# Norm statistics with one token per partition, and the first two weight units after a norm interleaved

**Trace summary.** One profiled execution on the slowest core, in us unless ns is written; L12 is line 12 of the kernel. 1 busy time (PEld: TensorE's weight loads), 2 busy tenths in 40 slices (PEclk: granted clock), 3 DMA queues, 4 the chain that ended last, 5 costly groups with the idle time before them and its releaser, 6 DMA issues.

```text
span 2422.6 us, 42109 instructions
## 1 busy us (share of the span) xinstructions
PE 2287.4 (94%) x14440; PEld 2074.1 (86%) x14440; DVE 1936.8 (80%) x2704; ACT 1523.5 (63%) x2073; POOL 51.4 (2%) x101
## 2 busy tenths in 40 slices
PE   7999999999999988899978799999999999999997
PEld 7889999898999987899978688888888888888886
DVE  6676799768679977777668688888888898989897
ACT  5666555666655555444452377777777777877775
POOL 0000010000001100011000000000000000000000
PEclk9999999999999998999989699999999999999999
DMA  6335587343458842368622299898989898989894
GB/s 231 140 122 191 208 304 268 137 141 122 157 200 302 296 156 70 122 248 307 243 89 103 85 356 359 340 369 321 378 315 380 319 375 311 384 316 379 313 380 173
DMA packets 90074, 606.38 MB, mean 250 GB/s; under 512 B 10000, under 2 KB 10128, under 8 KB 22544
## 3 DMA queue, kind: packets, MB, share of 16 engines
q1 hardware_dynamic: 76032, 554.51, 60.3%
q0 software_dynamic: 13968, 50.86, 6.2%
HBM read 604.29 MB, written 1.05 MB: 250 GB/s over the span
## 4 chain that ended last, share of the span: by engine, by line
PE 87%; DVE 6%; ACT 5%; issue 2%; DMA 0%; DVEq 0%; ACTq 0%; SPq 0%
PE bank L530 13%; PE bank L531 13%; PE bank L532 13%; PE bank L745 13%; PE bank L747 13%; PE bank L746 13%; PE bank L570 2%; ACT whi L834 2%; PE bank L754 1%; PE bank L806 1%; ACT work L895 1%; PE bank L791 1%; PE bank L702 1%; DVE wlo L1095 1%; DVE rows L1125 1%
## 5 line engine op out<-in xcount | busy, mean ns | idle before, releaser
L1095 DVE TENSOR_TENSOR wlo<-raw,whi 128x1024 fp32r<-128x1024 f32 x712 | 848.4, 1221 | 212.4 <-ACT whi L834 211.8
L834 ACT CAST whi<-raw 128x1024 fp32r<-128x1024 f32 x712 | 732.7, 1050 | 83.1 <-PE bank L747 53.4
L530 PE MATMUL bank<-nhi,whi 128*128 128x256 f32 x2048 | 603.5, 295 | 27.8 <-DVE nlo L1100 15.5
L531 PE MATMUL bank<-nhi,wlo 128*128 128x256 f32 x2048 | 591.0, 289 | 0.0
L532 PE MATMUL bank<-nlo,whi 128*128 128x256 f32 x2048 | 590.3, 288 | 0.0
L745 PE MATMUL bank<-whi,mhi 128*128 128x512 f32 x1344 | 529.8, 394 | 2.2 <-issue 2.2
L747 PE MATMUL bank<-whi,mlo 128*128 128x512 f32 x1344 | 524.4, 390 | 0.0
L746 PE MATMUL bank<-wlo,mhi 128*128 128x512 f32 x1344 | 523.5, 390 | 0.0
L530 PEld LDWEIGHTS bank<-nhi,whi 128*128 128x128 f32 x2048 | 403.6, 197 | 39.7 <-issue 36.3
L1095 DVE TENSOR_TENSOR wlo<-area,whi 128x1024 fp32r<-128x1024 f32 x336 | 391.1, 1219 | 26.9 <-ACT whi L834 26.9
L531 PEld LDWEIGHTS bank<-nhi,wlo 128*128 128x128 f32 x2048 | 405.3, 198 | 0.4
(11 more groups left out here) (255 smaller groups left out, 1866.2 us busy)
## 6 DMA issues: line engine op xcount, KB each, us to landing
raw<-weights SPq DMA_DIRECT2D x356, 1024.0 KB, 5.6
area<-weights SPq DMA_DIRECT2D x168, 1024.0 KB, 7.2
area<-ada POOLq DMA_DIRECT2D x96, 512.0 KB, 4.4
par<-params SPq DMA_DIRECT2D x1, 2754.0 KB, 16.5
h<-x_t SPq DMA_DIRECT2D x1, 1024.0 KB, 6.9
out_t<-area SPq DMA_DIRECT2D x1, 1024.0 KB, 3.9
cond<-cond_rows POOLq DMA_DIRECT2D x1, 512.0 KB, 4.7
par<-params SPq DMA_DIRECT2D x1, 105.0 KB, 6.7
```

Of the source, the lines that this page charges most:

```text
L530: mm(out, whi[:, slot, w], xh, start=start, stop=False, skip_group_check=True)
L531: mm(out, wlo[:, slot, w], xh, start=False, stop=False, skip_group_check=True)
L834: copy(whi[:, at.slot, :], src).then_inc(s["hi_ready"], 1)
L1095: TT(wlo[:, at.slot, :], at.source()[0], whi[:, at.slot, :].bitcast(F32), SUB).then_inc(s["lo_ready"], 1)
```

**Starting point.**

- median of 3 runs: 2425.28 us (2422.97 to 2425.38)
- the profiled execution: 2424.27 us, span 2422.6 us
- busy in the span: PE 94%, DVE 80%, ACT 63%, POOL 2%
- chain that ended last: PE 87%, DVE 6%, ACT 5%, issue 2%
- mean granted TensorE clock: 0.97 of full

**Reference program.**

```python
def rms_norm(x, w):
    xf = x.astype(jnp.float32)
    y = xf * lax.rsqrt(jnp.mean(xf * xf, axis=-1, keepdims=True) + RMS_EPS)
    return (y * w.astype(jnp.float32)).astype(x.dtype)

# first block, per layer
n = rms_norm(h, norm1_w[l]);  proj = n @ w_in[l];  h = h + mix @ w_out[l]
n = rms_norm(h, norm2_w[l]);  h = h + conv_ffn(n, ...)
# second block, per layer
h = rms_norm_2(x, mix_norm_g[l]) * (1.0 + scale_m) + shift_m
h = rms_norm_2(x, ffn_norm_g[l]) * (1.0 + scale_f) + shift_f
```

**Modification.** The sum's matmuls swap operands: squared tiles become the weights and 128 columns of ones the moving side, so that one token's sum stands in each partition, over all columns, for either half of the tokens. Root and reciprocal are taken on one column of each half. Two matmuls with the identity spread the result back over partitions, in PSUM, from where the scaling reads it. VectorE scales all eight tiles first and takes the eight rests behind them. TensorE runs the high halves of the first two units tile by tile together, and then the low halves of the one and of the other. The identity moves to the part of the parameters that is loaded first.

```diff
     add("ones", P)
     add("eps", 2)
+    add("ident", P)
...
+        root = sb("root", [P, 2])
+        inverse = sb("inverse", [P, 2])
...
+        def norm_bank(m):
+
+            return bank[1 if m == 2 * DEPTH + 1 else 0]
...
+            def up_two(at, other):
+
+
+                pe.wait_ge(s["lo_ready"], other.u + 1)
+                if other.cn >= 4:
+                    pe.wait_ge(s["psum_free"], other.n - 3)
+                for k in range(KB):
+                    w = slice(k * P, k * P + P)
+                    pe.wait_ge(s["nhi_ready"], KB * (fresh[0] - 1) + k + 1)
+                    for a in (at, other):
+                        mm(a.bank[:, 0, :], whi[:, a.slot, w], nhi[:, k, :], start=k == 0, stop=False,
+                           skip_group_check=True)
+                        mm(a.bank[:, 0, :], wlo[:, a.slot, w], nhi[:, k, :], start=False, stop=False,
+                           skip_group_check=True)
+                for a in (at, other):
+                    for k in range(KB):
+                        w = slice(k * P, k * P + P)
+                        if a is at:
+                            pe.wait_ge(s["nlo_ready"], KB * (fresh[0] - 1) + k + 1)
+                        last = mm(a.bank[:, 0, :], whi[:, a.slot, w], nlo[:, k, :], start=False, stop=k == KB - 1,
+                                  skip_group_check=True)
+                    last.then_inc(s["unit_done"], 1)
+
             def up(at, *args):
+                if fresh[0]:
+                    up_two(at, At(at.cu + 1, at.cn + 1, at.cj))
+                    fresh[0], paired[0] = 0, True
+                    return
+                if paired[0]:
+                    paired[0] = False
+                    return
...
-                    if fresh[0]:
-                        pe.wait_ge(s["nlo_ready"], KB * (fresh[0] - 1) + k + 1)
...
-                    last = mm(bank[0][:, 0, :], cols("ones"), nf[:, k, :], start=k == 0, stop=k == KB - 1)
+                    for c in range(2):
+                        last = mm(norm_bank(m)[:, 0, HALF * c:HALF * c + HALF], nf[:, k, HALF * c:HALF * c + HALF],
+                                  cols("ones"), start=k == 0 and c == 0, stop=k == KB - 1, skip_group_check=True)
                 last.then_inc(s["ssq_ready"], 1)
+                pe.wait_ge(s["inverse_ready"], m + 1)
+                for c in range(2):
+                    last = mm(norm_bank(m)[:, 1, HALF * c:HALF * c + HALF], inverse[:, c:c + 1].to_broadcast([P, P]),
+                              cols("ident"), start=True, stop=True)
+                last.then_inc(s["scale_ready"], 1)
...
-                A(row1, bank[0][:, 0, :], ACT.Sqrt, scale=1.0 / D, bias=epsilon(eps)).then_inc(s["root_ready"], 1)
+                A(root[:, :], norm_bank(m)[:, 0, 0:T:HALF], ACT.Sqrt, scale=1.0 / D, bias=epsilon(eps)).then_inc(s["root_ready"], 1)
...
-                ch.link(nc.vector.reciprocal(rstd[:, :], row1[:, :]))
+                nc.vector.reciprocal(inverse[:, :], root[:, :]).then_inc(s["inverse_ready"], 1)
+                dve.wait_ge(s["scale_ready"], m + 1)
                 for k in range(KB):
                     dst = h if how == "plain" else nf
-                    ins = STT(dst[:, k, :], h[:, k, :], gain(m, k), rstd[:, :], MUL, MUL)
+                    ins = STT(dst[:, k, :], h[:, k, :], gain(m, k), norm_bank(m)[:, 1, :], MUL, MUL)
...
-                        if k and how != "whole":
-                            norm_rest(m, k - 1)
                 if how in ("first", "split", "shift"):
-                    norm_rest(m, KB - 1)
+                    for k in range(KB):
+                        norm_rest(m, k)
```

More of the change, by code:

```diff
@@ L78, in _columns @@
             add(f"{name}{l}", width)
-    for name, width in (("adab", ADA), ("final1", 8), ("final2", 8), ("rw", 64), ("rb", 8), ("ident", P),
+    for name, width in (("adab", ADA), ("final1", 8), ("final2", 8), ("rw", 64), ("rb", 8),
                         ("triu", P), ("tril", P), ("rcount", 2 * T), ("before", 64),
@@ L177, in build @@
         for name in """par_in late_in x_in cond_in cond_ready ada_used hi_ready lo_ready unit_done bank_done psum_free
-                h_ready sq_ready ssq_ready root_ready n_ready nhi_ready nlo_ready fin_ready
+                h_ready sq_ready ssq_ready root_ready inverse_ready scale_ready n_ready nhi_ready nlo_ready fin_ready
                 flin_ready silu_ready hid_ready ahi_ready alo_ready
@@ L524, in _ @@
             mm = nc.tensor.matmul
-            fresh = [0]
+            fresh, paired = [0], [False]
             def three(out, slot, tile, xh, xl, start, stop):
@@ L538, in up @@
                 for k in range(KB):
-                    if fresh[0]:
-                        pe.wait_ge(s["nlo_ready"], KB * (fresh[0] - 1) + k + 1)
                     last = three(at.bank[:, 0, :], at.slot, k, nhi[:, k, :], nlo[:, k, :],
                                  k == 0, k == KB - 1)
-                fresh[0] = 0
                 last.then_inc(s["unit_done"], 1)
```

**Effect.** Change in run time: -1.0%.

The kernel after takes 2398.9 us (median of 4 runs, 2398.48 to 2400.77) against 2424.47 before (4 runs); the ratio is 0.9897, 95% interval 0.9879 to 0.9914. That is 25.6 us less; 20.7 were forecast.

The account below looks back on a forecast made before the run. It took the chain that ends last to bound the kernel, with TensorE idle around its ten norms. Scale path 10.5 plus order 10.5 less load 0.3 gave near 20.7 us saved, so 2404.6; predicted 2405 us, range 2396 to 2414.

Parts of the forecast that it names:

- The scale path: Root to first scaled tile in ten norms: 2.3 us becomes about 1.25, 1.05 saved each, 10.5 us in all.
- the strongest way to a slower kernel: Sum's short passes bound by weight load, 0.22 us each: 7.0 for 3.6 per norm, 2442 us; slower had chance 0.03.
- The order of the two units: First two units behind seven norms: the pair ends sooner behind the first scaled tile, 1.5 us each, 10.5 in all.
- The two cases of the forecast: Pair's end behind first scaled tile: 7.1 us at full clock (2.9 saved), 9.1 if clock falls some 5 us (0.9 saved).
- the mixture: Seven norms' pairs: a mix of full and fallen clock expected, less something given back, 1.5 us saved each.
- What was given back: First two units: some saving lost where VectorE must split weights and evict two units at once; within the 1.5 us each.
- The larger first load: First parameter load: grows and costs 0.3 us against the savings.

**Why the prediction was right, and where it was short.**

**Main cause.** The kernel is 25.6 us faster since TensorE, which the chain follows for 87% of the span, stood still or ran slowly behind each of ten norms (numbered 0 to 9) for less time. Two things did it: the first scaled tile starts 1.30 us behind the end of the sum in place of 2.33, ten times; and the first two weight units after a norm ("the pair") are done sooner behind the first scaled tile, at 7.1 us in place of 9.7 to 10.0 in norms 0 to 2, where TensorE's clock stays up, and at 7.6 in place of 10.3 to 10.9 in the three norms with a shift. With the new statistics alone (the swapped sum, root and reciprocal on two columns, and the spreading) the kernel took 2412.4 us, with the new order of units and rests alone 2414.0, with both 2398.9, before 2424.5 to 2424.7.

**The scale path (from the root to the first scaled tile; forecast 1.05 us a norm, 10.5 in all): right.** It is 1.03 us shorter. A root of two columns took 0.26 us, the reciprocal 0.17 (1.75 over 256 columns), the two spreading matmuls 0.7 with their drain. Against it the sum took 3.59 us on the chain in place of 3.47, which had been taken as equal. So about 0.9 us is left; norm 4, followed directly by another norm, gained 0.92, which makes 9.2 in ten norms.

**The sum by shorter passes (the strongest way to a slower kernel, 0.22 us a pass and 2442 us): did not come.** 32 passes of 128 columns took 3.59 us, 0.112 each. The forecast had read this price off a row of 32 passes with 8 columns that took 7.0 us, and had guessed that they ran at half clock; the trace of the kernel before shows that they did:

```profile
1361.50:1368.40 6.90, 6.90 (x33) 6.90 (x34) 0.00 (x0) 0.00 (x0) 0.00 (x0) 0.50 0.00 0
```

**The order of the two units (forecast 1.5 us a norm, 10.5 in all): mechanism right, term too small.** On top of the new statistics it gave 13.5 us (2412.4 to 2398.9). The two cases of the forecast were the pair's end at 7.1 with a full clock and at 9.1 with one that is low for some 5 us. The first was exact: 7.13 in norms 0 to 2. The second was met by no norm: with the order alone, where the clock falls behind every norm, it was low for 3.4 us in five norms and the pair ended at 8.37 in four of them, 1.24 us late; in the two where it was low for 6.8 us (the old order's own length in six of its seven) the pair was 2.0 late. And the mixture was wrong: in the full change the clock stayed up behind six of the seven norms and was low for 3.4 us behind one. Behind the five norms after which TensorE leads at once, 13.4 us came from the order (18.0 shorter, less five times 0.92), 2.7 each.

How much of it is the clock: filling TensorE's gap with work of no use, with the new order and the old statistics, held the clock at 1.00 and took the kernel from 2414.0 to 2407.8, 6.2 us. The same filling with the old order brought 2.6 us in one run, and the pair's end came only 0.3 us a norm sooner. The clock pays where TensorE sets the pace, and the new order is what makes it do so. By the Trainium skill, "TensorE: Matmul & The Clock Gate", Part 1: The HAM clock gate, the engine has two clocks, 1.2 GHz when idle and 2.4 when busy, and the point of the change moves from run to run since the monitor runs free of the program. The trace agrees on the two levels, granted 0.50 or 1.00 here. A change between runs of one kernel it cannot show, but within one run the same gap behind seven norms lost the clock behind one.

**VectorE's part.** TensorE's order needs VectorE's. With TensorE's new order and the rests left between the scaled tiles the pair ended at 8.4 even with a full clock, and the kernel took 2408.8 us. A scaled tile every 0.40 us keeps TensorE busy with its four matmuls of 0.12; one every 0.73 leaves it idle for about 0.25 each time (0.73 less four times 0.12). VectorE's order without TensorE's was not run.

**What was given back (forecast: VectorE splitting weights and evicting two units at once): it was elsewhere.** Behind norms 1, 2, 3 and 6 nothing was: the stretches are shorter by as much as the pair and the scale path are. In norms 5 and 7, before the pooling mixers, the third unit began 6.1 and 4.1 us earlier from the sum's start on, but the next norm only 3.5 and 2.3. ScalarE's diagonals for the convolution overwrite the scaled tiles, so they wait for VectorE's last rest, which the new order puts last and ends hardly sooner (6.4 us behind the first scaled tile, before 7.0); the chain that ended last follows these diagonals there. Timeline of the kernel after, norm 5:

```profile
894.34 3.25 DVE L1188 SCALAR_TENSOR_TENSOR nlo<-area,mod,nhi 128x256 fp32r<-128x256 f32 x8
894.92 1.03 ACT L875 CAST whi<-raw 128x1024 fp32r<-128x1024 f32 x1
...
897.63 2.75 ACT L1030 ACTIVATE area<-par 128x128 f32<-128x128 f32 x9 [1.67 <-DVE nlo L1188]
```

With the statistics alone these two norms already gained 4.9 us of the 5.8 that the full change gives them; the order added 0.8 to both together. Of the 4.9, 2.4 is the sum of norm 5, which no longer ran at the lower clock. No term of the forecast had it, and it was in part luck: with the same gap before it, the kernel with the rests between the scaled tiles needed 5.5 us for it. First the kernel before, then the kernel after:

```profile
900.85 6.21 PE L570 MATMUL bank<-area,par 128*128 128x256 f32 x16 [4.00 <-ACT area L842]
886.06 3.84 PE L605 MATMUL bank<-par,area 128*128 128x128 f32 x32 [1.63 <-ACT area L883]
```

That the diagonals would start sooner with other tiles to write to was not tried.

**Left over.** The larger first load cost 0.17 us (forecast 0.3). The stretch of the experts gave 0.25 us where norm 8 should have given 0.92; why was not followed. The parts: 9.2 of the scale path, 13.4 of order behind five norms, 3.9 more behind norms 5 and 7 (the 2.4 and the 0.8 are in it), less 0.7 for the load and the experts, are 25.8, the difference of the two spans. So the forecast of 20.7 was short by the order behind the norms whose clock stayed up, and by the sum of norm 5.

**What to carry to other kernels.**

Where a value per token is spread over all partitions, take its root and reciprocal before the spreading, on as few columns as there are: 1.75 us became 0.17, and two small matmuls for spreading cost 0.7. Behind a barrier, order work so that the engine on the chain gets first what it can use most of: high parts for two units at once, rests later, on both the engine that feeds and the one that is fed; with the fed engine's order alone the kernel took 2408.8 us in place of 2398.9. Before counting on it, look for who waits for the last of what was moved back, and at the granted clock on both sides of the gap.

**What was not expected of the hardware.**

The clock's fall depends on more than the length of one gap. With gaps of 0.55 and 1.10 us and 0.7 us of work between, it stayed at 1.00 behind six norms and fell behind one (norm 3). With the same gaps but the rests between the scaled tiles, which makes TensorE wait for each tile as well, it fell behind two (0 and 7). With the statistics alone, where 1.56 us or more stand in place of the 1.10, it fell behind all seven. Behind the norms the low stretch had two lengths in the traces: 3.4 us (norm 3 of the full change, five norms of the order alone) and 6.8 (norm 1 of the kernel before, norms 5 and 7 of the order alone). The sum of norm 5, right behind norm 4, ran at either clock with the same code before it, 3.8 or 5.5 us for 32 passes. One kernel's runs lay 7.6 us apart (2402.1 to 2409.7); the mean granted clock was 0.982 of full in the shortest and 0.976 in the two longest, so the clock is the likely reason, which no run tells apart.
